# Inputs laid out with features in partitions, the first panels in another order, and two norms' sums taken differently

## The chip, the cores and the metric

The kernel runs on one NeuronCore of a Trainium2 chip, the other cores idle. The metric is the device time of one execution in microseconds (us), as the median over runs of the same program.

## The reference

Two transformer layers stand one behind the other on 256 tokens of 1024 features, all in float32. The first adds three mixers (latent attention, a gated linear recurrence, and attention to 256 memory tokens) and a squared-ReLU feed-forward. The second has two grouped attentions over its own and 256 context tokens, layer norms, and a convolved gated feed-forward. Cut to what the change touches:

```python
h = rms_norm(x, g_mix)
proj = h @ w_in                              # q, c_kv, k_rope, q_gla, k_gla, v_gla, a, r, q_mem, gates
kv_m = rms_norm(mem, g_mem) @ w_mem_kv       # keys and values of the memory branch
x = x + y @ w_o                              # y: the three gated branches
x = x + jnp.square(jax.nn.relu(rms_norm(x, g_ffn) @ w_up)) @ w_down
...                                          # second layer: modulation, two attentions
hc = layer_norm_modulated(ctx)               # ctx_2, scaled and shifted, then @ w_in_2[:, keys and values]
...
x = layer_norm(alpha * x + gate * ffn(x), ln2_g, ln2_b)
```

## The kernel before, in words

Every product with a weight matrix is a **panel**: 512 columns (some narrower) of the weight, cut into **units** of two 128-row tiles. `panels()` (L84) lists them in the order in which all engines meet them. A unit passes five stations: SyncE's queue loads it into one of four ring slots `raw` (512 KB, L544); ScalarE rounds it to `whi` (`split`, L1366); VectorE subtracts to get `wlo` (`split`, L1876), which also frees the slot of `raw` for the next load; TensorE makes 12 matmuls (2 token tiles, 2 weight tiles, and the three products hi by lo, hi by hi, lo by hi; `unit`, L746). The loads run in order, each waiting until VectorE has split the unit four before it.

Nothing schedules the engines but the order in which each one's code is written. In the code of ScalarE and VectorE a call `ahead(pos)` does all splits up to unit `pos + 2` that are not done yet; everything else (evacuations, norms, softmaxes) stands between these calls. So where an instruction waits, every later split on that engine waits behind it.

The left operand of a panel must have features in partitions. Before the change TensorE turns the tokens by transposes (`turn_tokens`, L782): `mem` at the start, `h` (the scaled `x`) in panel MK2, `ctx_2` (tiles `hc`) in WOB0 and WOB1, the scaled `x` again (`h2`) in CX. `lt_act` rounds the turned tile on ScalarE (`lta_hi`, `ltb_hi`) and `lt_dve` makes the rest on VectorE (`lta_lo`, `ltb_lo`). Vectors (gains, biases) are loaded as rows and turned as well (L885).

The order at the start is MK0, MK1, MK2 (memory keys, then values), AQ, CK, GQ, GK, V0. The sums of squares of `mem` and `x` are ScalarE's (L1477). Later, WOB0 and WOB1 add the mixers to `x` (VectorE, L2479), ScalarE squares whole token tiles of 1024 (L1660), VectorE scales `x` into `work` (L2486), and TensorE turns that before CX's last unit. At the end `residual` (L2657, L2662), `moments` (`bn_stats`, L2666), `spread_of` (L2675) and the last multiplications (L2797, L2801) run on VectorE, with one square root on ScalarE between.

GpSimd makes the identity `ident` and masks, loads gains, and loads the modulation weights `wm` (L652), 2 MB at a time into one buffer.

## Time and profile before

| | us |
|---|---|
| median of 3 runs | 950.28 (949.56 to 950.49) |
| the profiled execution | 948.61 |
| its span, first to last instruction | 946.6 |
| TensorE busy | 913.7 (97%) |
| VectorE busy | 727.0 (77%) |
| ScalarE busy | 531.6 (56%) |
| GpSimd busy | 160.9 (17%) |

The span lies inside the execution; about 2 us of the execution are outside it. Shares of busy time are means over many stages, so they tell which engine carries the kernel and not what one stage waits for. The times of starts below count from the first instruction of the span.

### The profile page before, as it was taken

How to read it: one execution, taken by the hardware profiler on the slowest of the kernel's cores; microseconds unless marked ns; L12 is line 12 of the kernel's file. 1: busy time of each engine (PE TensorE's matmuls, PEld its weight loads, DVE VectorE, ACT ScalarE, POOL GpSimd, SP SyncE). 2: the span in 40 equal slices, each digit the busy share in tenths (PEclk: the TensorE clock that was granted, in tenths of full speed). 3: DMA queues.
4: the chain of work that ended last, by engine and by line, in shares of the span. 5: the costliest groups of instructions: out<-in, count | busy, mean ns of one | idle time of the engine just before them, and what ended most of it. 6: DMA issues, size and time to landing. Idle time of an engine off the chain costs nothing.

```text
span 946.6 us, 13747 instructions
## 1 busy us (share of the span) xinstructions
PE 913.7 (97%) x4684; PEld 733.8 (78%) x4684; DVE 727.0 (77%) x1036; ACT 531.6 (56%) x817; POOL 160.9 (17%) x247
## 2 busy tenths in 40 slices
PE   6999999999999999999999999999999899999996
PEld 5797788777777777888888887666678688888885
DVE  5787646967767778888587888875668889999977
ACT  6567564367766545555433344755674676666631
POOL 8000000123800000111021001460000024444400
PEclk9999999999999999999999999999999999999999
DMA  8765634777552356788588856322235465555571
GB/s 258 238 213 154 196 112 155 235 247 242 167 178 89 112 167 200 259 269 267 181 305 301 293 178 200 90 86 93 87 114 176 158 193 176 171 176 181 169 261 50
DMA packets 100034, 175.11 MB, mean 185 GB/s; under 512 B 8284, under 2 KB 36476, under 8 KB 99980
## 3 DMA queue, kind: packets, MB, share of 16 engines
q1 hardware_dynamic: 92748, 148.87, 48.7%
q0 software_dynamic: 7184, 25.50, 8.1%
q8 instruction: 32, 0.52, 0.2%
q14 instruction: 22, 0.18, 0.1%
q10 hardware_dynamic: 48, 0.04, 0.0%
HBM read 173.33 MB, written 1.05 MB: 184 GB/s over the span
## 4 chain that ended last, share of the span: by engine, by line
PE 56%; DVE 5%; ACT 2%; issue 1%; DMA 1%; DVEq 0%; ACTq 0%
PE acc L746 48%; PE turned L1231 2%; PE scores L1220 1%; PE turned L839 1%; PE turned L1332 1%; DVE wlo L1876 1%; PE turned L782 1%; PE turned L1120 1%; PE turned L1143 1%; DMA raw<-in_w_out 1%; ACT prob L1740 0%; DVE soft L2577 0%; ACT whi L1366 0%; DVE turn L1959 0%; DVE stat L2666 0%
## 5 line engine op out<-in xcount | busy, mean ns | idle before, releaser
L1876 DVE TENSOR_TENSOR wlo<-raw,whi 128x1024 fp32r<-128x1024 f32 (+2 forms) x270 | 346.0, 1302 | 92.2 <-ACT whi L1366 81.3
L1366 ACT CAST whi<-raw 128x1024 fp32r<-128x1024 f32 (+2 forms) x270 | 274.1, 1031 | 175.8 <-PE acc L746 129.2
L746 PE MATMUL acc<-whi,lta_lo 128*128 128x512 f32 (+2 forms) x576 | 229.8, 399 | 0.4 <-DVE wlo L1876 0.2
L746 PE MATMUL acc<-wlo,lta_hi 128*128 128x512 f32 (+2 forms) x576 | 222.2, 386 | 0.0
L746 PE MATMUL acc<-whi,lta_hi 128*128 128x512 f32 (+2 forms) x576 | 221.7, 385 | 0.0
L746 PEld LDWEIGHTS acc<-whi,lta_lo 128*128 128x128 f32 x576 | 108.2, 188 | 36.1 <-issue 13.0
L746 PEld LDWEIGHTS acc<-wlo,lta_hi 128*128 128x128 f32 x576 | 108.1, 188 | 22.3
L746 PEld LDWEIGHTS acc<-whi,lta_hi 128*128 128x128 f32 x576 | 108.4, 188 | 19.0
L746 PE MATMUL acc<-whi,ltb_lo 128*128 128x512 f32 (+1 forms) x272 | 108.2, 398 | 4.6 <-DVE ltb_lo L2710 2.4
L652 POOL DMA_DIRECT2D wm<-in_w_mod x48 | 34.4, 719 | 446.2 <-DVEq L2001 251.8
L746 PE MATMUL acc<-whi,ltb_hi 128*128 128x512 f32 (+1 forms) x272 | 105.1, 387 | 0.0
L746 PE MATMUL acc<-wlo,ltb_hi 128*128 128x512 f32 (+1 forms) x272 | 105.1, 387 | 0.0
L746 PEld LDWEIGHTS acc<-whi,ltb_lo 128*128 128x128 f32 x272 | 51.9, 191 | 19.5 <-DVE ltb_lo L2710 3.7
L746 PEld LDWEIGHTS acc<-wlo,ltb_hi 128*128 128x128 f32 x272 | 51.8, 190 | 10.3
L746 PEld LDWEIGHTS acc<-whi,ltb_hi 128*128 128x128 f32 x272 | 51.9, 191 | 9.2
L746 PE MATMUL acc<-whi,ff_lo 128*128 128x512 f32 x128 | 50.7, 396 | 0.0
L746 PE MATMUL acc<-wlo,ff_hi 128*128 128x512 f32 x128 | 49.8, 389 | 0.0
L746 PE MATMUL acc<-whi,ff_hi 128*128 128x512 f32 x128 | 49.8, 389 | 0.0
L709 POOL TENSOR_TENSOR conv<-conv 128x512 f32<-128x512 f32 x6 | 7.8, 1293 | 167.2 <-DVEq L2759 167.2
L746 PE MATMUL acc<-whi,act_lo 128*128 128x512 f32 x88 | 34.5, 392 | 0.0
L746 PE MATMUL acc<-wlo,act_hi 128*128 128x512 f32 x88 | 34.3, 389 | 0.0
L746 PE MATMUL acc<-whi,act_hi 128*128 128x512 f32 x88 | 34.2, 389 | 0.0
(354 smaller groups left out, 1309.1 us busy)
## 6 DMA issues: line engine op xcount, KB each, us to landing
raw<-in_w_in SPq DMA_DIRECT2D x88, 512.0 KB, 4.2
...
```

The lines of the kernel that those rows point to most:

```text
L652: pool.dma_start(wm[:, k], rows(a["w_mod_2"], k)[:, :, bass.ds(COLS * c, COLS)])\
L709: order.done(pool.tensor_tensor(cv[:, 2:4], cv[:, 0:2], cv[:, 2:4], ALU.mult))
L746: ins = pe.matmul(acc[s][:, t, 0:n], lhs[part][:, kt0 + kk, tok], w[:, u % RING, kk, 0:n], start=(opens and k == 0 and kk == 0 and j == 0) ...
L782: ins = pe.transpose(bank[:, 256 * kk + P * t:256 * kk + P * t + P], src[:, t, c:c + P], ident[:])
L839: ins = pe.transpose(bank[:, P * j:P * j + P], prob[:, e, P * j:P * j + P], ident[:])
L1120: ins = pe.transpose(tb[b][:, 256 * kk + P * t:256 * kk + P * t + P], up[c % 2][:, t, P * (2 * g + kk):P * (2 * g + kk) + P], ident[:])
L1143: ins = pe.matmul(bank[:, 2 * j:2 * j + 1], src[:, P * j:P * j + P], one_col[:], start=True, stop=True)
L1220: return [pe.matmul(banks[e][:, :], qT[br][64 * e:64 * e + 64, hp, P * t:P * t + P], kT[br][64 * e:64 * e + 64, 2 * hp // GROUP, :], start ...
L1231: pe.matmul(bank[HD * e:HD * e + HD, 0:P], v[:, group:group + HD], probT[:, e, P * kt:P * kt + P], start=(kt == 0), stop=(kt == 3))
L1332: ins = pe.transpose(tb[b][:, 256 * kk + P * t:256 * kk + P * t + P], upv[c % 2][:, t, P * (2 * g + kk):P * (2 * g + kk) + P], ident[:])
L1366: act.copy(whi[:, s, :, 0:n], raw[:, s, :, 0:n]).then_inc(hi_ready, 1)
L1876: dve.tensor_tensor(wlo[:, s, :, 0:n], raw[:, s, :, 0:n], whi[:, s, :, 0:n].bitcast(F32), ALU.subtract)\
```

## The change

The host passes `mem_t` and `ctx_t`, the same tokens with features in partitions, beside `mem` and `x`, and one array `columns` with all gains and biases already as columns. TensorE's transposes of `mem`, `ctx_2` and the vectors go, and with them the loads of their rows. The first unit is loaded, split and multiplied by halves (`first_unit`), and 24 transposes of the identity stand ahead of it on TensorE. MK0 moves behind GK, CK behind GQ, and with them the work on their results. GpSimd's modulation loads wait until V0 is evacuated. The sums for the norm behind WOB are taken by column halves, each behind its panel. The last norm takes its sums from `residual` itself (`accum_out`) and its squares on ScalarE. The core of the diff:

```diff
 
-    out = [(f"MK{c}", KT, 1) for c in range(3)]
...
-    out += [(n, KT, 1) for n in ("CK", "GQ", "GK", "V0", "V1", "R0", "R1", "Q0", "Q1", "Q2", "G20", "G21")]
+    out += [(n, KT, 1) for n in ("GQ", "CK", "GK", "MK0", "V0", "V1", "R0", "R1", "Q0", "Q1", "Q2", "G20", "G21")]
     out += [(f"UKV{c}", KV_RANK // P, 1) for c in range(4)]
     out += [(f"G{b}{c}", KT, 1) for b in (1, 0) for c in range(2)]
...
                     for first, src in loads_of(name, k):
+                        if u == 0:
+                            sp.dma_start(raw[:, 0, 0:1], src[:, 0:1]).then_inc(ev("first_landed"), 16)
+                            src = src[:, 1:2]
+                            sp.dma_start(raw[:, 0, 1:2], src).then_inc(landed[0], 16)
+                            continue
                         sp.dma_start(raw[:, u % RING, :, first:first + src.shape[2]], src)\
                           .then_inc(landed[u % RING], 16)
+                    if name == "MK1" and k == units_of(name) - 1:
+                        for t in range(T):
+                            sp.dma_start(memx[:, t], a["mem"][t * P:(t + 1) * P, :]).then_inc(ev(f"mem{t}_landed"), 16)
+                    if name == "MK2" and k < T:
+                        sp.dma_start(x[:, k], a["x"][k * P:(k + 1) * P, :]).then_inc(ev(f"x{k}_landed"), 16)
 
             for name in PLAN.no:
                 if name.startswith("WU"):
...
@@ -652,6 +657,8 @@
                         pool.dma_start(wm[:, k], rows(a["w_mod_2"], k)[:, :, bass.ds(COLS * c, COLS)])\
                             .then_inc(mod_landed[k], 16)
 
+            s, k = PLAN.bank("V0")
+            pool.wait_ge(panel_out[s], k + 2)
             mod_loads(0, 5)
 
             pool.wait_ge(ev("ck_normed"), 1)
...
 
+            def first_unit(lhs):
+
+                for kk in range(UNIT):
+                    pe.wait_ge(*((ev("first_split"), 1) if kk == 0 else (split_ready, RING + 1)))
+                    for t in range(T):
+                        tok = slice(t * P, (t + 1) * P)
+                        for j, (part, w) in enumerate([(1, whi), (0, whi), (0, wlo)]):
+                            ins = pe.matmul(acc[0][:, t], lhs[part][:, kk, tok], w[:, 0, kk],
+                                            start=(kk == 0 and j == 0), stop=False)
+                ins.then_inc(unit_used, 1)
+
             def unit(name, k, lhs, n=COLS, first_kt=None, i=None, per=0, tokens=range(T), announce=False):
 
...
+            for _ in range(24):
+                pe.transpose(sc[0][:, 0:P], ident[:], ident[:])
+            panel("MK1", ltb, new="me")
             for k in range(4):
-                if k == 1:
+                if k == 3:
                     pe.wait_ge(ev("h_scaled"), T)
-                if k >= 2:
-                    turn_tokens("h", work, groups=(2 * k - 4, 2 * k - 3))
+                    turn_tokens("h", work, groups=(0, 1))
                 unit("MK2", k, ltb)
+            turn_tokens("h", work, groups=(2, 3))
...
-            panel("CK", lta, NARROW["CK"])
+            panel("GQ", lta)
...
+            for k in range(units_of("CK")):
+                if k == 2:
+                    b, n = T_USE["aT"]
...
+                unit("CK", k, lta, NARROW["CK"])
             panel("GK", lta)
+            panel("MK0", ltb, 256)
             panel("V0", lta)
...
-            pe.wait_ge(ev("ctx_landed"), 16)
             for c in range(2):
                 for k in range(2):
                     lt_wait("y", 2 + k)
                     unit(f"WOB{c}", k, lta, first_kt=KT // 2 + UNIT * k)
-                    if k == 0:
-                        turn_tokens("hc", ar(8192, T, D), groups=(2 * c, 2 * c + 1))
...
+            act.dma_start(vcol[:], a["columns"][:, 0:96]).then_inc(ev("columns_landed"), 16)
+
+            act.wait_ge(ev("columns_landed"), 16)
+            for g in range(4):
+                lt_act("me", ltb, (g,))
+                ahead(g - 2)
 
             for name, src, s in (("me", memx, 0), ("h", x[:], 1)):
                 for t in range(T):
-                    act.wait_ge(ev(f"mem{t}_landed" if name == "me" else "x_landed"), 16)
+                    act.wait_ge(ev(f"mem{t}_landed" if name == "me" else f"x{t}_landed"), 16)
                     act.activation(prob[:].rearrange("p a b -> p (a b)"), src[:, t, :], ACT.Square,
                                    accum_out=stat[:, s, t:t + 1]).then_inc(ev(f"{name}_sum"), 1)
                     act.wait_ge(ev(f"{name}_sum"), t + 1)
-                ahead(2 + s)
+                    ahead(2 + s * (t + 1))
...
                 lt_act("y", lta, (2 + k,))
+            ahead(PLAN.unit["WOB0"] + 1)
+            lt_act("hc", ltb)
+            act.activation(stat[:, 0, 8:9], one_col[:], ACT.Sqrt)
+
             for c in range(2):
-                ahead(PLAN.unit[f"WOB{c}"] + 1)
-                lt_act("hc", ltb, (2 * c, 2 * c + 1))
-            act.activation(stat[:, 0, 8:9], one_col[:], ACT.Sqrt)
-            ahead(PLAN.unit["CX"])
-
-            for t in range(T):
-                act.wait_ge(ev("x1_ready"), 2)
-                act.activation(prob[:].rearrange("p a b -> p (a b)"), x[:, t, :], ACT.Square,
-                               accum_out=stat[:, 1, t:t + 1]).then_inc(ev("h2_sum"), 1)
-                act.wait_ge(ev("h2_sum"), t + 1)
+                act.wait_ge(ev("x1_ready"), c + 1)
+                for t in range(T):
+                    n = 2 * c + t
+                    act.activation(prob[:, t], x[:, t, COLS * c:COLS * c + COLS], ACT.Square,
+                                   accum_out=stat[:, 1, 4 + n:5 + n]).then_inc(ev("h2_sum"), 1)
+                    act.wait_ge(ev("h2_sum"), n + 1)
+                if c == 0:
+                    ahead(PLAN.unit["CX"])
...
-                root("ln2", t)
+                act.wait_ge(ev("ln2_mean"), t + 1)
+                order.done(act.activation(prob[:].rearrange("p a b -> p (a b)"), x[:, t], ACT.Square, bias=ln_sums[:, t, 2:3],
+                                          accum_out=ln_sums[:, t, 3:4]))
+                act.activation(ln_sums[:, t, 4:5], ln_sums[:, t, 3:4], ACT.Sqrt, bias=ln_sums[:, t, 5:6],
...
+            ahead(PLAN.unit["GK"] - 1)
+            for v, s, _ in views[:T]:
+                squares(v, scratch, s)
+            var(stat[:, 2, 0:8], DQ_MEM).then_inc(ev("mq_var"), 1)
+            ahead(PLAN.unit["GK"])
+            evacuated("CK")
...
+                ahead(PLAN.unit["GK"] + 1)
+            done(var(stat[:, 3, 0:2], KV_RANK))
+            var(stat[:, 3, 2:4], ROPE).then_inc(ev("ck_var"), 1)
+
+            ahead(PLAN.unit["MK0"])
             dve.wait_ge(ev("zln_ready"), 1)
             done(dve.scalar_tensor_tensor(zb, zb, 0.0, ze, ALU.min, ALU.subtract))
             done(dve.tensor_scalar(zb, zb, 1.0 / 16.0, None, ALU.mult))
+            ahead(PLAN.unit["MK0"] + 1)
             done(dve.tensor_tensor_scan(arena[:, 6144:7168], arena[:, 13312:14336], arena[:, 11264:12288], 0.0,
                                         ALU.mult, ALU.add))
-            ahead(PLAN.unit["V0"] + 1)
+            ahead(PLAN.unit["MK0"] + 2)
             inverse("ck", stat[:, 3, 0:4])
             for t in range(T):
                 done(dve.tensor_scalar(ck[:, t, 0:256], ck[:, t, 0:256], stat[:, 3, t:t + 1], None, ALU.mult))
...
+            evacuated("MK0")
+            for v, s, _ in views[T:]:
+                squares(v, scratch, s)
+            var(stat[:, 2, 8:16], DQ_MEM).then_inc(ev("mk_var"), 1)
+            ahead(PLAN.unit["V0"] + 1)
...
                 lt_dve("y", lta, groups=(2 + k,))
+            ahead(PLAN.unit["WOB0"] + 1)
+            dve.wait_ge(ev("ctx_landed"), 16)
+            lt_dve("hc", ltb, modx[:, 8:16], modx[:, 0:8], sent=ctxT)
             for c in range(2):
                 name, part = f"WOB{c}", slice(COLS * c, COLS * c + COLS)
-                ahead(PLAN.unit[name] + 1)
-                lt_dve("hc", ltb, modx[:, 8:16], modx[:, 0:8], (2 * c, 2 * c + 1))
-                p = panel_wait(name)
-                frees(name, dve.tensor_tensor(x[:, :, part], x[:, :, part], p[:], ALU.add))
+                ahead(last_unit(name))
+                dve.wait_ge(unit_used, RING + last_unit(name) + 1)
+                frees(name, dve.tensor_tensor(x[:, :, part], x[:, :, part], acc[PLAN.bank(name)[0]][:], ALU.add))
                 dve.sem_inc(ev("x1_ready"), 1)
-            dve.wait_ge(ev("h2_sum"), T)
-            dve.tensor_scalar(stat[:, 1, 2:4], stat[:, 1, 0:2], 1.0 / D, EPS, ALU.mult, ALU.add)\
...
                     done(ins)
-                done(dve.scalar_tensor_tensor(x[:, t, part], x[:, t, part], ALPHA, work[:, t, part], ALU.mult, ALU.add))
+                done(dve.scalar_tensor_tensor(x[:, t, part], x[:, t, part], ALPHA, work[:, t, part], ALU.mult, ALU.add,
+                                              accum_out=total))
 
             def moments(g, t):
 
...
-            first_half("gate2", "DN")
+            done(dve.memset(ln_sums[:, :, 5:6], LN_EPS))
+            first_half("gate2", "DN", lambda t: ln_sums[:, t, 0:1])
...
-                residual("DN", 1, t)
-                moments(1, t)
-                spread_of("ln2", t)
+                residual("DN", 1, t, ln_sums[:, t, 1:2])
+                mean = ln_sums[:, t, 2:3]
+                dve.tensor_scalar(mean, ln_sums[:, t, 0:1], ln_sums[:, t, 1:2], -1.0 / D, ALU.add, ALU.mult)\
+                   .then_inc(ev("ln2_mean"), 1)
+                dve.wait_ge(ev("ln2_mean"), t + 1)
                 halves_of = (slice(0, COLS), slice(COLS, D))
                 for half in halves_of:
-                    done(dve.scalar_tensor_tensor(work[:, t, half], x[:, t, half], mean_of(t), lnrow[:, 0, half],
-                                                  ALU.subtract, ALU.mult))
-                v = inverse_spread("ln2", t)
+                    done(dve.scalar_tensor_tensor(work[:, t, half], x[:, t, half], mean, lnrow[:, 0, half],
+                                                  ALU.add, ALU.mult))
+                v = ln_sums[:, t, 4:5]
+                dve.wait_ge(ev("ln2_std"), t + 1)
+                done(dve.reciprocal(v, v))
...
+
+
+def laid_out(inputs):
+
+    arrays = {f"in_{name}": np.ascontiguousarray(inputs[name]) for name in _INS}
+    conv = np.asarray(inputs["conv_w_2"]).reshape(3, 2 * FF2)
+    arrays["in_columns"] = np.ascontiguousarray(np.concatenate(
+        [in_columns(inputs[name]) for name, _ in COLUMNS] + [in_columns(conv[i]) for i in range(3)]
+        + [in_columns(inputs[name]) for name in ("conv_b_2", "ln1_g_2", "ln1_b_2")], axis=1))
+    arrays["in_mem_t"], arrays["in_ctx_t"] = turned_tokens(inputs["mem"]), turned_tokens(inputs["ctx_2"])
+    return arrays
```

ScalarE at the start. `vcol` holds the gains, `ltb_hi` is the rounded memory operand, `whi` the rounded weights. Before:

```order
L1469 DMA arena<-in_g_mem 8x128
L1366 ACT_TABLE_LOAD [waits unit_used]
L1366 CAST whi<-raw 128x2x256 [waits weights_landed0]
L1406 CAST ltb_hi<-turn 128x512 [waits turned_free1]
L1366 CAST whi<-raw 128x2x256 [waits unit_used,weights_landed1]
L1406 CAST ltb_hi<-turn 128x512 [waits turned_free0]
```

and with the change:

```order
L1487 DMA vcol<-in_columns 128x96
L1415 ACT_TABLE_LOAD [waits memT0_landed]
L1415 ACTIVATE ltb_hi<-arena,vcol 128x256 [waits columns_landed]
L1415 ACTIVATE ltb_hi<-arena,vcol 128x256
L1371 CAST whi<-raw 128x512 [waits first_landed]
L1373 CAST whi<-raw 128x512 [waits weights_landed0]
L1415 ACTIVATE ltb_hi<-arena,vcol 128x256 [waits memT1_landed]
L1415 ACTIVATE ltb_hi<-arena,vcol 128x256
L1378 CAST whi<-raw 128x1024 [waits unit_used,weights_landed1]
```

The rounding of the operand now comes ahead of the first weights, and the load of the activation table carries the wait for the first piece of `mem_t`, where it carried one for a semaphore that is set at the start.

VectorE around WOB0, WOB1 and CX (`modx` is the context's scale and shift, L2479 and L2514 add a panel to `x`, `whi`/`wlo` rows are splits of CX's units). Before:

```order
L1959 TENSOR_SCALAR turn<-turned,modx 128x256 [waits turned_full1,stationary_ready]
L1959 TENSOR_SCALAR turn<-turned,modx 128x256
L1959 TENSOR_SCALAR turn<-turned,modx 128x256 [waits turned_full0,stationary_ready]
L1959 TENSOR_SCALAR turn<-turned,modx 128x256
L1941 TENSOR_TENSOR ltb_lo<-turn,ltb_hi 128x512 [waits stationary_hi] x2
L1876 TENSOR_TENSOR wlo<-raw,whi 128x1024 [waits hi_ready]
L2479 TENSOR_TENSOR x_res<-x_res,acc 128x2x512 [waits unit_used]
L1876 TENSOR_TENSOR wlo<-raw,whi 128x1024 [waits panel_out0,hi_ready]
L1959 TENSOR_SCALAR turn<-turned,modx 128x256 [waits turned_full1,stationary_ready]
L1959 TENSOR_SCALAR turn<-turned,modx 128x256
L1959 TENSOR_SCALAR turn<-turned,modx 128x256 [waits turned_full0,stationary_ready]
L1959 TENSOR_SCALAR turn<-turned,modx 128x256
```

and with the change:

```order
L2000 TENSOR_SCALAR turn<-arena,modx 128x256
L1978 TENSOR_TENSOR ltb_lo<-turn,ltb_hi 128x512 [waits stationary_hi]
L2000 TENSOR_SCALAR turn<-arena,modx 128x256 [waits stationary_ready]
L2000 TENSOR_SCALAR turn<-arena,modx 128x256
L1978 TENSOR_TENSOR ltb_lo<-turn,ltb_hi 128x512 [waits stationary_hi]
L2000 TENSOR_SCALAR turn<-arena,modx 128x256 [waits stationary_ready]
L2000 TENSOR_SCALAR turn<-arena,modx 128x256
L1978 TENSOR_TENSOR ltb_lo<-turn,ltb_hi 128x512 [waits stationary_hi] x2
L2514 TENSOR_TENSOR x_res<-x_res,acc 128x2x512 [waits unit_used]
L1913 TENSOR_TENSOR wlo<-raw,whi 128x1024 [waits panel_out0,hi_ready]
L1913 TENSOR_TENSOR wlo<-raw,whi 128x1024 [waits hi_ready]
L2514 TENSOR_TENSOR x_res<-x_res,acc 128x2x512 [waits unit_used]
```

The four groups of `hc` stood in two pairs with a split behind the first pair; now all four stand ahead of the addition of WOB0, and CX's first splits behind that. On ScalarE the same place (L1424 rounds `hc`, L1683 squares `x`, L1378 rounds a unit; the first unit here is WOB1's last, the next three are CX's) is with the change:

```order
L1378 CAST whi<-raw 128x1024 [waits unit_used,weights_landed3]
L1424 CAST ltb_hi<-turn 128x512 [waits hc_scaled] x4
L1677 ACT_TABLE_LOAD
L1677 ACTIVATE stat<-strip_cols 128x1
L1683 ACTIVATE prob,stat<-x_res 128x512 [waits x1_ready]
L1683 ACTIVATE prob,stat<-x_res 128x512 [waits h2_sum]
L1378 CAST whi<-raw 128x1024 [waits unit_used,weights_landed0,h2_sum]
L1378 CAST whi<-raw 128x1024 [waits unit_used,weights_landed1]
L1378 CAST whi<-raw 128x1024 [waits unit_used,weights_landed2]
L1683 ACTIVATE prob,stat<-x_res 128x512 [waits x1_ready]
```

CX's first unit is now rounded behind two squares that wait for the addition of WOB0, where before two units were rounded between the pairs of `hc`.

VectorE between GK and V0 (`work` and the 2-wide `stat` are the squares of `ck`, 2x256 splits are MK0's, L2230 is the running sum of the decay, the 1024 splits are V0's):

```order
L2021 TENSOR_SCALAR stat<-stat 128x2 [waits dve_order] x2
L1913 TENSOR_TENSOR wlo<-raw,whi 128x2x256 [waits hi_ready] x3
L2227 SCALAR_TENSOR_TENSOR arena<-arena 128x1024 [waits zln_ready]
L2228 TENSOR_SCALAR arena<-arena 128x1024 [waits dve_order]
L1913 TENSOR_TENSOR wlo<-raw,whi 128x2x256 [waits hi_ready,dve_order]
L2230 SCALAR_TENSOR_TENSOR arena<-arena 128x1024
L1913 TENSOR_TENSOR wlo<-raw,whi 128x1024 [waits hi_ready,dve_order]
L2025 RECIPROCAL stat<-stat 128x4 [waits ck_std]
L2235 TENSOR_SCALAR arena<-arena,stat 128x256 [waits dve_order] x2
L2025 RECIPROCAL stat<-stat 128x8 [waits dve_order,mq_std]
L1913 TENSOR_TENSOR wlo<-raw,whi 128x1024 [waits hi_ready,gains_landed,dve_order]
L1913 TENSOR_TENSOR wlo<-raw,whi 128x1024 [waits hi_ready]
```

Before, these rows of the decay stood among splits of GK and V0 that had run ahead of TensorE, with no narrow panel between.

## Rows read from the trace of the kernel before

**Rows 1.** The page, busy time of the engine that carries the kernel.
```profile
PE 913.7 (97%) x4684; PEld 733.8 (78%) x4684; DVE 727.0 (77%) x1036; ACT 531.6 (56%) x817; POOL 160.9 (17%) x247
```
**Rows 2.** Timelines of TensorE and GpSimd: start, duration, line, tiles, count [idle before, releaser].
```profile
6.05 3.17 PE L782 MATMUL turned<-ident,arena 128*128 128x128 f32 x12 [2.33 <-DMA arena<-in_mem]
...
71.62 1.99 PE L925 MATMUL turned<-arena 16*128 16x256 f32 x8
...
95.97 1.03 PE L782 MATMUL turned<-ident,arena 128*128 128x128 f32 x8
...
1.37 0.29 POOL L608 TENSOR_SCALAR_AFFINE_SELECT ident<-ident 128x128 f32<-128x128 f32 x1 [0.23 <-POOL ident L607]
```
**Rows 3.** Windows of L746: stretch, length, TensorE busy (count), weight loads, clock, DMA.
```profile
47.05:53.06 6.01, 6.01 (x49) 6.01 (x48) 1.00 0.54 164
53.06:60.39 7.33, 7.29 (x50) 6.92 (x48) 1.00 0.61 198
...
10.73:13.46 2.73, 2.73 (x12) 2.73 (x13) 1.00 1.04 340
15.16:18.04 2.88, 2.88 (x26) 2.83 (x24) 1.00 0.82 249
360.87:377.36 16.49, 16.49 (x72) 13.29 (x72) 1.00 0.69 235
```
**Rows 4.** Windows, all engines (PE, PEld, DVE, ACT, POOL), clock, DMA share, GB/s.
```profile
0.00:3.00 3.00, 0.00 (x0) 0.00 (x0) 0.00 (x0) 1.28 (x1) 1.89 (x11) 1.00 0.27 74
3.00:6.00 3.00, 0.24 (x1) 0.18 (x1) 0.17 (x1) 0.00 (x0) 2.62 (x56) 1.00 1.00 369
```
**Rows 5.** Timeline of ScalarE, first 46 us.
```profile
1.66 1.28 ACT L1366 ACT_TABLE_LOAD   x1 [1.66 <-PEq L728]
6.64 0.62 ACT L1366 CAST whi<-raw 128x512 fp32r<-128x512 f32 x1 [3.70 <-DMA raw<-in_w_mem_kv]
...
17.62 1.05 ACT L1477 ACTIVATE prob<-x_res 128x1024 f32<-128x1024 f32 x1
18.58 0.19 ACT L1477 ACTIVATION_READ_ACCUMULATOR prob<-x_res 128x1 f32 x1
...
40.43 1.56 ACT L1400 ACTIVATE lta_hi<-turned,vcol 128x256 fp32r<-128x256 f32 x4
```
**Rows 6.** Timeline of VectorE, start to 71 us.
```profile
7.97 0.68 DVE L1876 TENSOR_TENSOR wlo<-raw,whi 128x512 fp32r<-128x512 f32 x1
...
41.79 1.89 DVE L1924 SCALAR_TENSOR_TENSOR lta_lo<-turned,vcol,lta_hi 128x256 fp32r<-128x256 f32 x4
...
70.15 1.23 DVE L1876 TENSOR_TENSOR wlo<-raw,whi 128x1024 fp32r<-128x1024 f32 x1 [0.40 <-ACT whi L1366]
```
**Rows 7.** Windows of VectorE: squares of heads, squares of `ck`, decay.
```profile
53.92:57.74 3.82, 3.55 (x10) 1.00 0.73 253
61.80:65.02 3.22, 2.91 (x11) 1.00 0.91 254
87.50:91.77 4.27, 4.20 (x4) 1.00 0.79 245
```
**Rows 8.** Timelines of TensorE, VectorE and ScalarE around WOB1 and CX.
```profile
345.37 0.39 PE L746 MATMUL acc<-whi,ltb_lo 128*128 128x512 f32 x1
...
355.77 1.09 PE L782 MATMUL turned<-ident,work 128*128 128x128 f32 x8 [2.08 <-DVE work L2486]
...
336.56 1.89 DVE L1959 TENSOR_SCALAR turn<-turned,modx 128x256 f32<-128x256 f32 x4
338.38 1.46 DVE L1941 TENSOR_TENSOR ltb_lo<-turn,ltb_hi 128x512 fp32r<-128x512 f32 x2
...
354.30 1.41 DVE L2486 TENSOR_SCALAR work<-x_res,stat 128x1024 f32<-128x1024 f32 x2
```
**Rows 9.** Timeline of VectorE behind the last matmul.
```profile
934.39 0.69 DVE L2666 BATCH_NORM_STATS2 stat<-x_res 128x6 f32<-128x512 f32 x1
...
937.00 0.16 DVE L2682 RECIPROCAL stat<-stat 128x1 f32<-128x1 f32 x1
```

297 lines of the change are left out of this document (149 added, 148 removed).

## The prediction

> **What bounds the kernel now.** I read the page first: TensorE is busy 97% of the span [rows 1], so only what it waits for, or does needlessly, can be gained, and any other engine's work counts only where TensorE waits for it. Its timeline shows where that is: at the start, around CX, and behind the last matmul. At the start TensorE first turns `mem`, from 6.05, and the first unit's stretch begins at 10.73 [rows 2, 3]. There the windows show a second loss. 12 matmuls of 256 columns take 2.73 us, while 24 of the same size take 2.88 us from 15.16 on [rows 3]: the lower and the higher of TensorE's two levels, 1.2 and 2.4 GHz, though the granted clock reads 1.00 in both. The other end of the stretch that the change rewrites is the turn of the memory queries behind V0, at 95.97 [rows 2]. At CX TensorE waits 2.08 us for the scaled `x` [rows 8]. The tail is VectorE's chain of one norm after the other [rows 9].
>
> **The start: when can the first matmul run?** The first 3 us move 74 GB/s, 0.22 MB, the next 3 us 369 GB/s, 1.11 MB [rows 4]. Ahead of and with MK0's first unit stood 1.31 MB, and ScalarE had it at 6.64 [rows 5], about 0.7 after its bytes. So the first piece of `mem_t`, 0.26 MB, lands near 3.8. Then, by the new order: the table load, which used to run at 1.66 and now waits for this piece, 1.28; two roundings of the operand, 0.39 each; VectorE's two remainders, 0.47 each; the split of half a unit, 0.68 [rows 5, 6]. That makes 3.8 + 1.28 + 0.78 + 0.95 + 0.68, or 7.5, and with a semaphore 7.6. The rounding of the half unit, 0.62, lies beside the remainders. A whole first unit would take 0.6 more in VectorE's split and the same in the rounding. The 24 turns of the identity start at 1.7, when GpSimd has made it [rows 2]; at 12 in 3.17 us they end between 5 and 8, by the level they run at, and cost nothing before 7.6 and at most 0.4. I take it that the clock is at its higher level when the first unit comes. If not, four units of MK1 can lose what MK0's first two lost, some 1.6 us.
>
> The Trainium skill's page TensorE: Matmul & The Clock Gate (Part 1) says that an idle array stands at the lower clock and that sustained activity releases it. The slow first units in the trace agree. By the page the turns of the identity should do what MK0's first matmuls did.
>
> **From there to the turn behind V0.** The work is the same as before without the turns of `mem` and of the vectors. Five panels of four units at 2.75 (16.49 for six units) are 55.0; AQ 6.0; CK 7.3; MK0 at the higher level 2 x 2.88; two turns of `h` 2.0; the gate's products 2.0 and a small turn 0.1 [rows 2, 3]. Sum 78.2, so the turn would come at 85.8 if TensorE never waited.
>
> Does it wait? ScalarE between the loads has two squarings of `mem` and two of `x`, 1.24 each [rows 5], among the roundings of MK2's units. Followed in the new order, VectorE ends the split of MK2's second unit near 21.2, when TensorE wants it at 21.4: no wait, with nothing to spare. The scaled `x` is there about 1 us ahead of its turn before MK2's last unit. The narrow AQ units come just in time.
>
> At V0 I expect a wait. From the gate products on, TensorE has two units of CK, GK and MK0: 3.6 + 11.0 + 5.8 = 20.4. VectorE has in the same stretch: half of the gate's additions, 0.9 like two remainders of 256 columns; four splits of GK 4.9; half of the heads' squares 1.9; the squares of `ck` 3.2; four splits of MK0 2.7; the decay 4.3; and V0's first split 1.23 [rows 6, 7]. That is 19.1, and it stands still for ScalarE some 2.5 (the absolute value and a rounding ahead of GK's second unit, the root ahead of MK0's first rounding). 21.6 against 20.4 makes 1.2 of waiting; the narrow MK0 no longer gives VectorE the time that GK or V0 gave. Its last unit waits another 0.3 behind the squares of the memory keys. Bounds: 0, if those pauses overlap the splits, and 3, if the evacuation of GK is on ScalarE's path as well. The turn comes at 87.3 rather than 95.97: **8.7 gained**.
>
> The loads of the modulation weights go from 20 us to behind V0; 2 MB there share the queue with V1's units. TensorE has about four units, 11 us, between the issue of a load and its use, so I cost it at nothing; without that cover it is 0 to 2.
>
> **WOB to CX.** Two turns of `hc` go from TensorE, 0.85 each, so CX could start at 343.7 and not 345.37 [rows 8]. But VectorE starts on `hc` at 336.6 as before and now does all four groups first: by the old prices, 8 scalings at 0.47 and 4 remainders at 0.73, 6.7; the scalings now read another memory, where scaling 1024 elements takes 0.7 [rows 8], so between 4.4 and 6.7. I take 5.3, nearer to the shorter instructions. Then the addition of WOB0, 1.23 like a split; ScalarE's two half squares, 0.62 and 0.19 each; the rounding of CX's first unit, 1.05; its split, 1.23 [rows 5, 6]. 336.6 + 5.3 + 1.2 + 1.6 + 1.05 + 1.23 is 347.0, and CX starts there, 3.3 after TensorE is free. Three units of 2.75 later, at 355.3, `h2` is turned; the scaled `x` is ready near 353.5 by then (addition of WOB1 done 349.5, squares 1.6, sums and root 0.9, scaling 1.41), so the old wait of 2.08 is gone, and its place was taken before CX. Before, this turn began at 355.77: **0.4 gained**. Bounds: with 6.7 for `hc` a loss of 1.0; with splits that never wait a gain of 3.8.
>
> **The tail.** For each of the two token tiles, 2.61 lie between the start of the last `bn_stats` (934.39) and the reciprocal (937.00) [rows 9]. In their place come: the read of the sum that `residual` leaves, which the trace shows on ScalarE alone at 0.19 and which I take as 0.19 (bounds 0 and 0.7, a `bn_stats`); the mean 0.16; ScalarE's square 1.05 and read 0.19; a root, taken at 0.2 like the read; an allowance of 0.15 for the semaphores [rows 5, 9]. That is 1.9, and VectorE's two multiplications hide beside the square. 0.7 each, **1.4 gained**; bounds 0.4 and 1.8. The early `bn_stats` on the first halves ran while TensorE still worked and are worth nothing.
>
> The page VectorE: DVE Perf Modes of the Trainium skill (Two Vector instructions with no wait between them) says that an operation that writes out its accumulator is two instructions. No row here shows one on VectorE; by the page the read is there, and the sum stays.
>
> **Sum.** 8.7 + 0.4 + 1.4 = 10.5. The profiled execution took 948.61 and would take 938.1. The median stands 1.67 higher, at 950.28, so I forecast **939.8**. A measurement can tell about 0.2%, 1.9 us, from no change.
>
> **Rivals.**
> *A. CX does not wait.* If ScalarE's squares and VectorE's `hc` leave CX's first split in time, the whole 3.8 is gained: 936.4. For it speaks that the sums are taken early; against it, that the splits stand behind them in the same queues. Chance 0.11.
> *B. The loads bound the start.* 7.3 MB must land before MK2's last unit is rounded at 25.6. At 369 GB/s they are there at 22.9; the traffic fell to 249 in a stretch of the old start [rows 3], though small loads that are now gone stood there. At 270 it is 4.3 late, so 944.1. Chance 0.14.
> *C. TensorE's lower clock.* A wide unit takes 5.46 at the lower level in place of 2.75. If that level holds from the first matmul of MK1, or from CX after its wait of 3.3, longer than four units, the 10.5 are eaten; with five units the time is 953.3, slower than now. Against it: before, with TensorE at work from 6.05, the rise lies between 13.46 and 15.16 [rows 2, 3], and now it works without a gap from 1.7. Chance 0.03.
> By the page on the clock gate named above, CX's new idle stretch is what may bring the lower clock back; for one unit that would make 942.5, and no stretch in the trace shows it.
> *D. Parts do not act*, as when the first matmul stays near 10.7 for a load I have not seen late: 943. Chance 0.02.
>
> **How the numbers follow.** The forecast itself has 0.70, with 936.9 to 942.8 as its own range (waits at V0 0 to 3, CX 1 later, the clock at the first unit). The range of 934.5 to 944.5 adds A and B and leaves C out. All but C are faster by over 0.2%, and a little of B's far end is not: 0.95, 0.02 for the same, 0.03 for slower.
>
> **What would show it.** First matmul of a weight at 7.6, each of 512 columns 0.23 after the one before; the turn behind V0 at 87; a wait on VectorE's `wlo` of about 1.2 at V0 and one of about 3.3 at CX, and none on `work` before `h2`; the reciprocals of the last norm 1.9 after the residuals. I am wrong if CX starts without a wait, if ScalarE waits for weights through MK2, or if units of 512 columns take over 5 us anywhere.

## The result, and the profile after

The changed kernel takes **944.39 us** (median of 4 runs, 943.75 to 945.29); the kernel before, run beside it, 950.35. The ratio is 0.994, with a 95% interval of 0.9925 to 0.9956. It is faster, as forecast, but by 6.0 us and not by 10.5: 944.39 lies at the far edge of the range, 934.5 to 944.5. The profiled execution took 944.15, its span 942.5. The two profiled executions differ by only 4.5 us, since that of the kernel before (948.61) lies 1.7 under its median; the gains below are read between these two.

Where the gain comes and goes is read at five places of TensorE's and VectorE's timelines (us; the forecast's gain is the sum of its terms up to there):

| | before | after | gained | forecast |
|---|---|---|---|---|
| first matmul of a weight | 10.73 | 9.45 | 1.28 | 3.1 |
| turn behind V0 | 95.97 | 90.71 | 5.26 | 8.7 |
| turn of `h2` | 355.77 | 353.10 | 2.67 | 9.1 |
| start of the last matmul | 937.86 | 934.67 | 3.19 | 9.1 |
| last reciprocal | 942.58 | 938.48 | 4.10 | 10.5 |

So 3.4 are missing at the start, another 3.0 around CX and 0.5 in the tail; 0.5 came in the second layer, for which nothing was forecast.

**The start.** Timelines of SyncE, ScalarE, then TensorE (start, duration, line, tiles, count, [idle before, releaser]), which answer to [rows 2, 5]:

```profile
1.56 0.38 SPq L536 DMA_DIRECT2D arena<-in_mem_t  x1
...
5.47 1.28 ACT L1415 ACT_TABLE_LOAD   x1 [5.47 <-DMA arena<-in_mem_t]
7.58 0.60 ACT L1371 CAST whi<-raw 128x512 fp32r<-128x512 f32 x1
...
23.95 1.05 ACT L1378 CAST whi<-raw 128x1024 fp32r<-128x1024 f32 x1 [0.74 <-ACT prob L1497]
...
1.72 5.23 PE L905 MATMUL scores<-ident 128*128 128x128 f32 x24 [1.72 <-POOL ident L613]
9.45 0.47 PE L744 MATMUL acc<-whi,ltb_lo 128*128 128x512 f32 x1 [2.50 <-DVE wlo L1905]
9.76 0.40 PE L744 MATMUL acc<-whi,ltb_hi 128*128 128x512 f32 x1
...
11.19 0.63 PE L744 MATMUL acc<-wlo,ltb_hi 128*128 128x512 f32 x1
11.62 0.63 PE L744 MATMUL acc<-whi,ltb_lo 128*128 128x512 f32 x1
...
13.87 0.40 PE L767 MATMUL acc<-whi,ltb_lo 128*128 128x512 f32 x1
...
90.71 1.03 PE L803 MATMUL turned<-ident,arena 128*128 128x128 f32 x8
```

Two things differ from the forecast. ScalarE waits for the first piece of `mem_t` until 5.47, not 3.8. And the turns of the identity end at 6.95, TensorE then stands 2.50 us, and the first unit runs from 9.45 to 13.87: 4.42 us instead of 2.75. Its third matmul still comes 0.23 after the second; from 10.3 on they come 0.43 apart. The windows (columns as in [rows 3, 4]) give the granted clock:

```profile
9.00:10.00 1.00, 0.55 (x3) 0.49 (x4) 1.00 (x3) 0.84 (x3) 0.87 (x2) 1.00 1.03 360
10.00:11.00 1.00, 1.00 (x4) 0.80 (x3) 0.98 (x3) 1.00 (x2) 0.82 (x3) 0.54 1.01 369
11.00:12.00 1.00, 1.00 (x3) 0.76 (x3) 1.00 (x2) 0.73 (x3) 0.98 (x1) 0.50 1.06 410
```

0.50 is the level of 1.2 GHz. Behind 13.87 TensorE does not stand until 37.95, and at V0 it waits 0.85.

**Around CX.** TensorE, then VectorE and ScalarE, which answer to [rows 8]:

```profile
342.06 0.77 PE L767 MATMUL acc<-whi,ltb_lo 128*128 128x512 f32 x1 [3.68 <-DVE wlo L1913]
...
353.10 1.03 PE L803 MATMUL turned<-ident,work 128*128 128x128 f32 x8
...
331.25 1.38 DVE L2000 TENSOR_SCALAR turn<-arena,modx 128x256 f32<-128x256 f32 x4
...
336.80 1.21 DVE L2514 TENSOR_TENSOR x_res<-x_res,acc 128x1024 f32<-128x1024 f32 x1
340.69 2.36 DVE L1913 TENSOR_TENSOR wlo<-raw,whi 128x1024 fp32r<-128x1024 f32 x2 [2.67 <-ACT whi L1378]
...
339.62 2.94 ACT L1378 CAST whi<-raw 128x1024 fp32r<-128x1024 f32 x3
```

The wait is the forecast one, 3.68 us: `hc` takes VectorE from 331.25 to 336.80, then come WOB0's addition, ScalarE's half squares, the rounding and the split. What was not forecast stands in the windows behind it:

```profile
338.00:342.00 4.00, 0.39 (x2) 0.00 (x0) 1.32 (x3) 3.83 (x7) 0.00 (x0) 0.90 0.00 0
342.00:345.00 3.00, 2.94 (x7) 2.39 (x8) 2.85 (x3) 1.28 (x3) 0.00 (x0) 0.50 0.53 180
345.00:348.00 3.00, 3.00 (x8) 2.33 (x8) 2.38 (x6) 1.86 (x4) 0.00 (x0) 0.50 0.84 263
```

Three units of CX take 11.04 us (342.06 to 353.10) instead of 8.25.

**The tail.** VectorE, answering to [rows 9]:

```profile
931.10 0.08 DVE L2699 DVE_READ_ACCUMULATOR x_res<-x_res,work 128x1 f32 x1
931.22 0.21 DVE L2834 TENSOR_SCALAR ln_sums<-ln_sums 128x1 f32<-128x1 f32 x1
...
933.14 0.16 DVE L2843 RECIPROCAL ln_sums<-ln_sums 128x1 f32<-128x1 f32 x1
...
935.10 0.69 DVE L2694 TENSOR_TENSOR work<-acc,gate_row 128x512 f32<-128x512 f32 x1 [0.35 <-PE acc L767]
```

The second token tile now waits for TensorE. In the kernel before it began at 938.53, right behind the first tile's work.

### The profile page after: what moved, and what is told of

Read it like the earlier page. It is cut to its first block, busy times and chain, and to the rows that moved or that the text cites. A ratio compares the mean times of both kernels' runs of the same rounds, so it can differ in the third digit from the quotient of the medians.

```text
span 942.5 us, 13710 instructions
## 1 busy us (share of the span) xinstructions
PE 913.4 (97%) x4672; PEld 736.0 (78%) x4672; DVE 720.6 (76%) x1030; ACT 534.1 (57%) x830; POOL 161.5 (17%) x247
## 4 chain that ended last, share of the span: by engine, by line
PE 58%; DVE 4%; ACT 2%; issue 1%; DVEq 0%
PE acc L767 50%; PE turned L1237 2%; PE scores L1226 1%; PE turned L860 1%; DVE wlo L1913 1%; PE turned L1338 1%; PE turned L1126 1%; PE turned L1149 1%; PE turned L803 1%; ACT prob L1765 0%; DVE soft L2614 0%; DVE turn L2000 0%; PE turned L1241 0%; ACT whi L1378 0%; ACT turn L1822 0%
## 5 line engine op out<-in xcount | busy, mean ns | idle before, releaser
L1913 DVE TENSOR_TENSOR wlo<-raw,whi 128x1024 fp32r<-128x1024 f32 (+3 forms) x269 | 345.0, 1302 | 87.7 <-ACT whi L1378 76.8
L1378 ACT CAST whi<-raw 128x1024 fp32r<-128x1024 f32 (+3 forms) x269 | 272.8, 1032 | 164.6 <-PE acc L767 134.6
L767 PEld LDWEIGHTS acc<-wlo,ltb_hi 128*128 128x128 f32 x268 | 51.1, 191 | 10.3
```

What stands on the lines that cost most here:

```text
L767: ins = pe.matmul(acc[s][:, t, 0:n], lhs[part][:, kt0 + kk, tok], w[:, u % RING, kk, 0:n], start=(opens and k == 0 and kk == 0 and j == 0) ...
L1378: act.copy(whi[:, s, :, 0:n], raw[:, s, :, 0:n]).then_inc(hi_ready, 1)
L1913: dve.tensor_tensor(wlo[:, s, :, 0:n], raw[:, s, :, 0:n], whi[:, s, :, 0:n].bitcast(F32), ALU.subtract)\
```

## The experiments

All are the changed kernel with the edit named. Executions of one kernel differ by 1 to 6 us, and the kernel before, run beside each group, has medians from 949.32 to 950.67. So small effects are read from the traces, one execution each, and medians settle only larger ones. "Turn" is the turn behind V0 in the profiled execution, "first" the first matmul of a weight and, behind it, the length of the first unit.

| run | median (lowest to highest, runs) | before beside it | ratio, 95% | first, length | turn |
|---|---|---|---|---|---|
| the change | 944.39 (943.75 to 945.29, 4) | 950.35 | 0.9925 to 0.9956 | 9.45, 4.42 | 90.71 |
| cx_between | 943.00 (942.21 to 945.00, 5) | 949.32 | 0.9923 to 0.9950 | 9.58, 4.37 | 94.42 |
| cx_filled | 944.22 (942.36 to 945.98, 6) | 949.32 | 0.9930 to 0.9956 | 9.44, 5.25 | 95.25 |
| cx_order | 938.54 (937.06 to 938.67, 4) | 950.12 | 0.9857 to 0.9891 | 9.44, 2.84 | 91.90 |
| turns_35 | 943.48 (942.28 to 947.21, 6) | 949.32 | 0.9925 to 0.9959 | 9.46, 2.82 | 90.46 |
| turns_0 | 944.56 (941.25 to 945.26, 6) | 949.32 | 0.9929 to 0.9959 | 9.40, 4.62 | 90.81 |
| start_fed | 941.95 (941.37 to 944.14, 5) | 950.12 | 0.9901 to 0.9929 | 8.19, -- | 91.59 |
| start_gains_late | 944.49 (943.32 to 946.08, 5) | 950.12 | 0.9924 to 0.9954 | 8.47, -- | 91.84 |
| start_light | 942.61 (942.10 to 943.25, 5) | 950.01 | 0.9910 to 0.9937 | 8.11, -- | 88.72 |
| start_mem_late | 944.83 (944.05 to 946.49, 5) | 950.01 | 0.9938 to 0.9965 | 8.29, -- | 90.34 |
| first_early | 945.42 (941.98 to 946.95, 6) | 950.67 | 0.9933 to 0.9960 | 9.01, 2.84 | 88.97 |
| first_alone | 948.67 (1 run) | 950.67 | -- | 8.74, -- | 96.39 |
| tail_old | 946.45 (944.06 to 949.87, 9) | 950.12 | 0.9951 to 0.9981 | 9.46, 4.42 | 91.16 |
| best_a | 936.36 (935.98 to 938.24, 4) | 950.01 | 0.9847 to 0.9877 | 8.11, -- | 89.29 |
| best_b | 938.54 (937.24 to 939.77, 4) | 950.01 | 0.9864 to 0.9894 | 8.17, -- | 91.66 |
| best_c | 935.82 (935.27 to 936.75, 5) | 950.67 | 0.9836 to 0.9861 | 7.95, 2.97 | 88.47 |

(-- where the length holds a wait for the second unit's operands, or where there is no interval.)

### CX: is it the order, the work, or the clock?

**cx_between** puts CX's first two splits between the groups of `hc`:

```diff
-            lt_dve("hc", ltb, modx[:, 8:16], modx[:, 0:8], sent=ctxT)
+            for c in range(2):
+                lt_dve("hc", ltb, modx[:, 8:16], modx[:, 0:8], groups=(2 * c, 2 * c + 1), sent=ctxT)
+                ahead(PLAN.unit["WOB0"] + 2 + c)
```

(and the same for ScalarE's roundings).

> The changed kernel with one edit: on ScalarE and VectorE the first two splits of CX go between the groups of hc, as in the kernel before, instead of behind hc, WOB0's addition and the half squares. Theory (order): the 3.7 us for which TensorE stands ahead of CX are the queue order alone, and the lower granted clock behind them (0.50 from 342 to 348 us) follows from that idle. Then the wait goes to under 0.5 us, the first CX unit takes 2.73 us instead of 5.26, and the time falls by 5 to 6.5 us, to 938 to 939.5. Rival (hc): hc on VectorE is what is late, whatever the order; then a wait of 2 us or more moves to WOB1 or to CX, or to the turn of h2, and the time falls by less than 2.5 us, to 942 or more.

TensorE, then VectorE:

```profile
344.59 0.47 PE L767 MATMUL acc<-whi,ltb_lo 128*128 128x512 f32 x1 [2.49 <-issue]
...
343.28 2.58 DVE L2518 TENSOR_TENSOR x_res<-x_res,acc 128x1024 f32<-128x1024 f32 x2
```

Both theories miss something. A wait of 2.49 stays ahead of CX, but it is no longer for a split (VectorE has ended the first one by 343.4): CX begins when the first of the two additions ends, near 344.5, for CX accumulates in the bank that WOB0 used (panels alternate between two banks), and that addition now stood behind all of `hc`. The profile names no releaser; cx_order, below, bears the reading out. The clock stayed at 1.00 here, so the three units took 8.28 us.

**cx_filled** leaves the wait and puts 17 turns of the identity into it on TensorE.

> The changed kernel with one edit: 17 turns of the identity (0.218 us each at the start, 3.7 us) on TensorE in the wait ahead of CX, into a scores bank that is free; the wait itself stays. Theory (idle lets the clock fall): the granted clock stays near 1.0 behind the wait, the first two CX units take 2.73 us each instead of 5.26 and 3.05, and the time falls by 2.5 to 3 us, to 941.4 to 942. Rival (the clock falls there whatever TensorE did): the first CX units stay over 4 us and the time is 943.5 to 945.

```profile
346.62 0.47 PE L767 MATMUL acc<-whi,ltb_lo 128*128 128x512 f32 x1 [1.81 <-DVE wlo L1915]
...
354.88 1.03 PE L803 MATMUL turned<-ident,work 128*128 128x128 f32 x8
...
346.60:349.00 2.40, 2.38 (x11) 2.00 (x12) 2.25 (x3) 0.68 (x2) 0.00 (x0) 1.00 0.47 125
```

The 17 turns took 2.02 us and not the 3.7 expected, so 1.81 of the wait stayed idle; still the granted clock reads 1.00 behind it. CX starts as long after the turn behind V0 as in the change (251.37 and 251.35), and from there to the turn of `h2` it is 8.26 us against 11.04: in the change the lower clock costs 2.8 us, and it comes of the idle. The median, 944.22, does not show the 2.8. The profiled execution was the slowest of the six, with a turn behind V0 4.5 us later than the change's though its start is not edited (below); what the other five lost is not shown.

**cx_order** has the order of the kernel before: half of `hc`, CX's first split, WOB0's addition, CX's second split, then the rest. VectorE's part of the edit (ScalarE's roundings follow the same order, with the load of the root's table ahead of them):

```diff
-            lt_dve("hc", ltb, modx[:, 8:16], modx[:, 0:8], sent=ctxT)
             for c in range(2):
                 name, part = f"WOB{c}", slice(COLS * c, COLS * c + COLS)
-                ahead(last_unit(name))
+                lt_dve("hc", ltb, modx[:, 8:16], modx[:, 0:8], groups=(2 * c, 2 * c + 1), sent=ctxT)
+                ahead(last_unit(name) + 1 - c)
...
                 dve.sem_inc(ev("x1_ready"), 1)
-            ahead(PLAN.unit["CX"])
+                ahead(PLAN.unit["WOB0"] + 3 + c)
```

> The changed kernel with the queues of ScalarE and VectorE reordered around CX as in the kernel before: half of hc, CX's first split, WOB0's addition (which frees the bank that CX starts in), CX's second split, then the other half of hc and WOB1's addition; the half squares stay. Theory (order): VectorE's and ScalarE's work is short enough, only its order makes TensorE stand; CX starts within 0.3 us of WOB1's end, its units take 2.73 us each, h2 is turned 8.2 to 9 us behind the end of WOB1 (14.7 in the changed kernel) and the time falls by 5.5 to 6.5 us, to 938 to 939. Rival (VectorE's queue is full): over 1.5 us of waiting stays ahead of CX or moves to h2, and the time falls by less than 4.5 us, to 940 or more.

VectorE, TensorE, and two windows:

```profile
335.48 1.23 DVE L1915 TENSOR_TENSOR wlo<-raw,whi 128x1024 fp32r<-128x1024 f32 x1 [0.25 <-ACT whi L1378]
336.62 1.21 DVE L2516 TENSOR_TENSOR x_res<-x_res,acc 128x1024 f32<-128x1024 f32 x1
...
347.61 1.04 PE L803 MATMUL turned<-ident,work 128*128 128x128 f32 x8
```

```profile
338.00:341.00 3.00, 3.00 (x15) 2.49 (x14) 2.90 (x6) 2.43 (x6) 0.00 (x0) 1.00 0.73 201
341.00:344.00 3.00, 3.00 (x15) 2.46 (x14) 2.85 (x4) 1.96 (x5) 0.00 (x0) 1.00 0.44 150
```

No wait at CX, none at `h2`, full clock; the time falls to 938.54, as the theory had it. VectorE has room for the new work in this section. Its order did not.

### The start: late operands, the clock, or the loads?

**turns_35** and **turns_0** change only the number of identity turns (24).

> The changed kernel with 35 identity turns at the start instead of 24, so that they end at about 9.35 us and the first matmul follows at once. Theory (the 2.5 us of idle between 6.95 and 9.45 let the clock fall): the first unit takes 2.73 us instead of 4.42, the turn behind V0 comes at 89.0 instead of 90.7, and the time falls by 1.5 to 1.8 us, to 942.6 to 942.9. Rival (the clock falls in the first microseconds whatever the turns): the first unit stays at 4.4 us and the time is within 0.4 us of 944.4.

> The changed kernel without the identity turns: TensorE does nothing until the first matmul. Theory (the 24 turns are worth little as they stand, since the clock falls behind them all the same): the first unit takes 4.4 to 5.5 us and the time rises by 0 to 1.2 us, to 944.4 to 945.6. Rival (the turns raise the clock, and the fall is a short remnant): the first two units run at half the clock throughout, 5.4 us each, and the time rises by 2 to 4 us, to 946.4 to 948.4.

```profile
9.46 0.47 PE L744 MATMUL acc<-whi,ltb_lo 128*128 128x512 f32 x1 [1.70 <-DVE wlo L1905]
9.77 0.40 PE L744 MATMUL acc<-whi,ltb_hi 128*128 128x512 f32 x1
```

That is turns_35, with 1.70 us of idle and a first unit of 2.82. This is turns_0:

```profile
9.96 0.63 PE L744 MATMUL acc<-whi,ltb_hi 128*128 128x512 f32 x1
10.38 0.63 PE L744 MATMUL acc<-wlo,ltb_hi 128*128 128x512 f32 x1
...
13.32 0.40 PE L744 MATMUL acc<-whi,ltb_lo 128*128 128x512 f32 x1
```

Without turns the first unit takes 4.62. What the 24 turns are worth cannot be told from that: with the same start it took 4.42 in the change, but 2.84 in cx_order and 5.25 in cx_filled. With 35 it was right in each of the seven profiled executions that have them (matmuls 0.23 apart from the second on), and the idle stretch behind the turns was at most 1.70 there. But at the turn behind V0 only 0.25 us of the 1.6 was left: in that execution TensorE stood again at MK2's third and fourth unit (0.39 and 0.16), and the third was rounded at 24.36, no earlier than in the change (23.95). So the loads became a suspect, rival B.

**start_fed** loads ScalarE's table before the wait for `mem_t`, and has 35 turns:

```diff
+            act.wait_ge(ev("ident_ready"), 1)
+            act.copy(stat[:, 0, 8:9], ident[:, 0:1])
             act.wait_ge(ev("columns_landed"), 16)
```

> The changed kernel with ScalarE's table loaded on the identity, ahead of the wait for mem_t, and 35 turns of the identity. Theory (loads bind the start, the prediction's case B): the first matmul comes at 8.0 to 8.4 us instead of 9.45 and the first unit takes 2.73, but ScalarE then stands longer for the third unit of MK2, and the turn behind V0 stays at 90 to 91 us (90.7 in the changed kernel); the time falls by less than 1 us, to 943.5 to 944.5. Rival (table and clock made the start late): the turn behind V0 comes at 87.5 to 88, and the time falls by 2.5 to 3 us, to 941.5 to 942.

The profiled execution has the turn at 91.59, which fits the theory, but it was the slowest of the five (944.14; the others 941.37 to 942.77). The median is 2.4 us under the change's, in the rival's range. That does not make all of it a gain at the start: in the profiled execution the three units of CX, which are not edited, took 9.90 and not 11.04: CX began at 343.01, and the granted clock reads 1.00 until 344 and 0.50 only from 345 on. Where the other four gained is not on record.

**start_gains_late** (GpSimd's loads of the gains wait for the conv columns), **start_light** (an eighth of `mem`) and **start_mem_late** (`mem` behind MK2) then took bytes out of the loads' way.

> As start_fed, and GpSimd's eight loads of the gains (0.33 MB in small packets, 5.5% of the DMA engines' time of the first 40 us) wait until the conv columns have landed. Theory (loads bind the start): the third unit of MK2 is rounded about 2 us earlier than in start_fed, the turn behind V0 comes at 88 to 89.5, and the time is 1 to 2 us under start_fed. Rival (the small loads take nothing from the large): the same as start_fed within 0.4 us at the turn behind V0.

> As start_fed, but only an eighth of mem's columns is loaded ahead of MK2's units (0.13 MB instead of 1.05 MB) and squared, so the output's sums of mem are incomplete. Theory (bytes bind the start): 0.92 MB less at 400 GB/s is 2.3 us, so MK2's third unit is rounded near 22 us (23.3 to 24.5 in the runs so far), MK2's last unit starts at 28 to 29 (30.6 to 31.9 so far), and the turn behind V0 comes at 88 to 89.5. Rival (ScalarE's table load, roots and evacuation, or VectorE, set the start): the third unit is rounded earlier but MK2's last unit still starts at 30.5 or later and the turn stays at 90.5 to 92.

> As start_fed, with mem's loads issued behind MK2's units and the small columns instead of ahead of them, and ScalarE and VectorE taking x's sums first and mem's after the split of MK2's last unit; the table of the root is loaded ahead of MK2's third unit. All work is done. Theory (bytes ahead of MK2 bind the start): as in start_light the third unit is rounded at 21.5 to 22.5, MK2's last unit starts at 27.5 to 29, the turn behind V0 comes at 88 to 89.5 and the time is 941.5 to 943. Rival (the wait only moves): the sums of mem and MK1's evacuation then hold up the roundings of h, AQ starts as late as before (34.5 us or later) and the turn stays at 90.5 to 92, the time at 943.5 to 945.

Against start_fed's 941.95, 0.92 MB less gave 942.61, and the two new orders 944.49 and 944.83: no gain in a median. The trace of start_light did what its theory had: third unit rounded at 20.51, MK2's last unit at 29.01, turn at 88.72. But that run also takes 1.5 us of squaring from ScalarE, so bytes and work are not told apart; and its CX took 11.00 where start_fed's took 9.90, which gives 1.1 us back. With all the bytes, first_early and best_c below have the turn at 88.97 and 88.47. That the bytes bind the start is thus not shown, nor ruled out for single executions.

In start_gains_late TensorE stood 1.36 us at the narrow units behind AQ's first ones, and the turn was start_fed's within 0.4, as its rival had it; in start_mem_late it stood 0.80 and 0.36 between the turns of `h`: the rival was right, the wait only moved.

What the traces show of the loads is scatter. With the same code at the start, MK2's third unit was rounded at 23.95 in the change, at 26.88 in cx_filled, and in cx_between here (the expectation of start_light, with its 23.3 to 24.5, leaves these two out):

```profile
23.55 1.06 ACT L1497 ACTIVATE prob<-x_res 128x1024 f32<-128x1024 f32 x1 [1.04 <-DMA x_res<-in_x]
...
27.19 1.05 ACT L1378 CAST whi<-raw 128x1024 fp32r<-128x1024 f32 x1 [2.49 <-issue]
```

which put its turn behind V0 to 94.42. ScalarE waited 1.04 us for the second tile of `x` there (0.57 in cx_filled, nothing in the change), and 2.49 more ahead of the rounding, for which the profile names no releaser. What that cost TensorE shows in cx_between's MK2, and the same at V0 in cx_filled, a line of TensorE and a window of each:

```profile
29.55 0.50 PE L767 MATMUL acc<-whi,ltb_lo 128*128 128x512 f32 x1 [1.81 <-DVE wlo L1915]
31.00:32.00 1.00, 1.00 (x4) 0.72 (x4) 0.70 (x2) 1.00 (x2) 0.00 (x0) 0.50 0.81 223
...
82.67 0.47 PE L767 MATMUL acc<-whi,lta_lo 128*128 128x512 f32 x1 [1.90 <-DVE wlo L1915]
85.00:86.00 1.00, 1.00 (x4) 0.81 (x3) 1.00 (x1) 0.47 (x1) 0.00 (x0) 0.50 0.42 162
```

Behind these waits the clock fell too, and one unit took 4.44 and 4.41 instead of 2.75. In cx_between the wait and the clock make 3.5 of the 3.7 us by which its turn is later than the change's.

**first_early** issues the load of `mem_t`'s first piece as SyncE's first instruction, **first_alone** holds the weights back until that piece has landed.

> The changed kernel with the load of mem_t's first piece as SyncE's first instruction, ahead of the semaphore that VectorE raises. Theory (issue): issued at 0.94 instead of 1.56, it lands 0.6 us earlier, at 4.9, the table load follows at once, and the first matmul comes at 8.85 instead of 9.45. Theory (shared queues): it also has 0.6 us more of the queues for itself and lands 1.0 to 1.7 earlier, at 3.8 to 4.5, with the first matmul at 7.8 to 8.5. In either case the time falls by 0.6 to 1.7 us at most, to 942.7 to 943.8.

> The changed kernel with SyncE waiting until mem_t's first piece has landed before it issues the first unit's weights. Theory (shared queues): the piece, issued at 1.56 us, lands at 3.7 to 4.3 instead of 5.47, and the weights land later for it. Rival (a load takes 3.9 us in the first microseconds whatever lies behind it): it lands at 5.2 to 5.5 as before, and the first matmul comes 2 us later or more.

First_early, SyncE and ScalarE, then first_alone, SyncE:

```profile
0.94 0.38 SPq L515 DMA_DIRECT2D arena<-in_mem_t  x1
...
5.07 1.28 ACT L1417 ACT_TABLE_LOAD   x1 [5.07 <-DMA arena<-in_mem_t]
```

```profile
1.56 0.38 SPq L536 DMA_DIRECT2D arena<-in_mem_t  x1
4.66 0.34 SPq L552 DMA_DIRECT2D raw<-in_w_mem_kv  x1
```

With nothing behind it on SyncE's queue the piece takes 3.1 us from issue to landing; with the weights behind it 3.9, issued earlier 4.1. So both causes are there: the issue 0.62 earlier brings the landing 0.40 forward (to 5.07), the weights held back 0.76 (to 4.71), between its theory's 4.3 at the latest and its rival's 5.2 at the earliest. In the seven profiled executions with the change's issue and its table load it lands between 5.42 and 5.60. First_early's first unit took 2.84, but its median is the change's or worse. Its six executions split by their mean granted clock: 941.98 and 942.54 at 0.996, 944.96 to 946.95 at 0.990 to 0.992. That the longer four lose their time to the clock fits; where in them it fell is not on record.

### The tail

**tail_old** has the last norm of the kernel before.

> The changed kernel with the last norm as in the kernel before (bn_stats on VectorE). Theory: the new norm is worth 0.9 us, since its second tile waits for TensorE's last matmul: from that matmul's end to the last reciprocal 4.3 us instead of 3.4; the time rises by 0.9, to 945.3. Rival (the prediction's 1.4, both tiles' savings in a row): it rises by 1.4, to 945.8.

From the start of the last matmul to the last reciprocal it is 4.72 (935.39 to 940.11), as before the change (4.72); in the change 3.81. The new norm is worth 0.91, not 1.4. The median, 2.1 above the change's, has a scatter of 5.8 and settles nothing finer.

### The best version

**best_a** is cx_order and start_fed, **best_b** cx_order and start_mem_late, **best_c** cx_order, start_fed with 31 turns, and first_early.

> cx_order and start_fed in one. If the loads bind the start, what start_fed does is worth nothing and the time is that of cx_order, 937.5 to 939; if table and clock made the start late, 935.5 to 936.5.

> cx_order and start_mem_late in one: the sum of both, 935.5 to 937 if start_mem_late gains 2 us at the turn behind V0, and 938 to 939 if it gains nothing.

> cx_order, start_fed (31 turns of the identity) and first_early in one. If the first piece's landing sets the start, the first matmul comes at 7.2 to 7.8 us and the time is 0.3 to 1 us under best_a, 935.4 to 936.1; if the second piece of mem_t or the weights then set it, the time is that of best_a within 0.3, 936.1 to 936.7.

best_a lies in its second case: 2.2 us under cx_order, about what start_fed gained over the change. best_b gains nothing over cx_order. best_c, at 935.82, beats both kernels, by 8.6 and 14.9 us; over best_a its 0.5 is within the scatter, and its first matmul came at 7.95, behind the 7.2 to 7.8 of its first case: ScalarE then waited for the columns, until 5.27.

## Why the prediction was right or wrong

Three steps failed: the landing of the first piece of `mem_t`, the clock at the first unit, and the clock behind CX's wait. A term of the tail was too large.

**The first matmul, 7.6 forecast, 9.45 measured.** The step that failed is the landing of the first piece at 3.8, taken as bytes over rate. It landed at 5.47; from there the chain was 3.98 long, against 3.8 in the sum. Before the change the first load was issued at 0.94, and the prediction took a rate from loads in flight together. Now the first issue comes at 1.56, behind a semaphore, and the piece, 0.26 MB or 0.7 us at the 369 GB/s of [rows 4], took 3.1 us in first_alone, a part that the bytes do not explain. The first weights there, as many bytes issued at 4.66, were rounded from 7.25 on, 2.6 us later. The Trainium skill's page DMA: Bandwidth & Descriptors (Anatomy of one DMA) gives a transfer on GpSimd's path a fixed part of about 2.0 us beside its bytes; carried over to SyncE's queue, an estimate by it is 2.6 us for this piece, which is nearer to both than bytes alone.

**The clock at the first unit.** "I take it that the clock is at its higher level" failed; its price was given, 1.6, and was 1.67 (4.42 less 2.75). The step overlooked that the turns end 2.5 us too early; the prediction itself, with their end between 5 and 8 and the first matmul at 7.6, left up to 2.6 us of idle there. 1.85 and 1.67 are the 3.4 of the start, less 0.1.

**From the first matmul to the turn behind V0** the sum held: 78.2 and 1.5 of waits were forecast, 79.7; measured 81.26 less the 1.67, 79.6. V0's wait was 0.85 for 1.2.

**The modulation loads** cost nothing, as forecast: they are issued at 92.81, and TensorE's waits between 97 and 325 us are those of before.

**CX.** The wait was seen, with its cause and nearly its size (3.68 for 3.3), and so was the end of the wait at `h2`. The step that failed is "Three units of 2.75 later": after that idle TensorE ran at 1.2 GHz for most of two units, which cost 2.8 (11.04 for 8.25). CX itself started 0.3 later than forecast, counted from the turn behind V0 (251.35 for 251.0); but for 0.1 of rounding the two make the 3.0. The prediction had the clock at CX as rival C, but asked for more than four units for it to count.

The Trainium skill's page TensorE: Matmul & The Clock Gate (Part 1), cited there for this place, has an idle array fall back to the lower clock, and the trace agrees: 0.50 behind 3.68 us of idle. The prediction priced that at one slow unit, 942.5, and left it out of the sum; the count of one was its own.

**The tail.** Each tile's chain became shorter by 0.67 from the residual's last step to the reciprocal (3.33 to 2.66 for the first tile), as the 0.7 had it. The term was mis-sized because the two were added: the second tile's gain is whole, the first's is cut by the 0.35 for which that tile now waits for TensorE. 0.9 for 1.4.

**From the profiled execution to the median.** The forecast adds 1.67, as the median before stood above its profiled execution. With the change it stands 0.24 above. So the terms are 6.0 us short in the profiled execution (944.15 for 938.1), but the median only 4.6 (944.39 for 939.8): that it lies inside the range is in part luck. What the other executions of the kernel before lose is not shown.

**The rivals.** A did not come; cx_order shows that most of it was there to be had, by another order. B gives the measured number, 944.1, by a mechanism that was not at work in the profiled execution: from 13.87 to 37.95, past all of MK2, TensorE does not stand there. In cx_between and cx_filled it does stand in MK2 (1.81, and 0.58 and 0.16), so single executions can lose time there, by the wait and by the clock behind it; that late loads are what makes the medians scatter is argued and not shown. C was right in kind, though not by its own condition of more than four units, and came at two places, at 1.7 and 2.8 us.
